# First layer's shift and scale in four column blocks instead of three, weight tiles loaded behind x, half of the squares on ScalarE

### What does this kernel compute?

```python
mod = jax.nn.silu(c) @ w_ada + b_ada                 # w_ada: 2048 x 6144
shift, scale, gate = jnp.split(mod, 3, axis=-1)
h = _rmsnorm(x, g_norm) * (1.0 + scale[:, None, :]) + shift[:, None, :]
cols = jnp.split(h @ w_in, np.cumsum(COL_SIZES)[:-1].tolist(), axis=-1)
```

### What does the change do?

`FIRST_BLOCKS` becomes four blocks of 4 k blocks, so that all 32 pieces are 4 k blocks by 512 columns. The four places of their own are gone, and `raw` holds no pieces: ten places are left, eight in the space of `hh` and `hl`, `xv` and the spare one. The parameters and the first two weight tiles are issued straight behind x, the masks behind piece 15 and behind a wait for the norm's sums, the third tile behind piece 9. ScalarE squares k blocks 8 to 15, into `t1`, `t2` and the space of the levels; VectorE adds four of them to its own sum, and TensorE takes the other four straight into the sum over the partitions (`norm_first`: ten products with ones). TensorE's program of the opening is written anew.

```diff
-FIRST_BLOCKS = ((0, 8), (8, 4), (12, 4))
+FIRST_BLOCKS = ((0, 4), (4, 4), (8, 4), (12, 4))
+ACT_SQUARES = 8
...
-        piece_at = [raw[:, 2 * j:2 * j + 2, :].rearrange("p a b -> p (a b)") for j in range(2)]
-        piece_at += [pieces_t[:, j * D:(j + 1) * D] for j in range(4)]
-        piece_at += [rows_t[:, x:x + D] for x in (0, D, 8 * TOK, 12 * TOK, 24 * TOK, 28 * TOK)]
-        piece_at += [xv[:, 0:D], spare_t[:]]
-        piece_slot = [0, 1, 2, 3, 4, 5, 10, 11, 12, 13, 6, 7, 8, 9, 10, 11, 12, 13, 8, 9, 10, 11, 12, 13, 9, 11, 12, 13, 9, 11, 12, 13]
+        piece_at = [rows_t[:, kb * TOK:kb * TOK + D] for kb in range(0, 2 * KB, 4)] + [xv[:, 0:D], spare_t[:]]
+        piece_slot = [6, 7, 8, 9, 4, 5, 0, 1, 2, 3, 6, 7, 8, 9, 5, 1, 2, 3, 6, 7, 8, 9, 2, 6, 3, 7, 8, 9, 3, 7, 8, 9]
...
+            params(0)
+            first_tiles(0)
             for p in range(FIRST_PIECES):
                 first_piece(p)
-                if p == 5:
-                    params(0)
-                if p == 11:
+                if p == 15:
+                    e.wait_ge(sq_sum, 1)
                     e.dma_start(levf[:, 0:LEVELS * 128], lm_d).then_inc(lm_in, 16)
                 if p == 9:
-                    e.wait_ge(piece_used, 2)
-                    first_tiles(0)
-                if p == 15:
                     load(2, 0, w_in[0].rearrange("(k p) n -> p k n", p=P)[:, :, COLS[KINDS[0]][2]:COLS[KINDS[0]][2] + HD])
...
+            def norm_first():
+
+                e.wait_ge(prm_taken, 2)
+                for kb in range(KB - 4, KB):
+                    e.wait_ge(sq_made, ACT_SQUARES - KB + kb + 1)
+                    for b in range(2):
+                        e.matmul(mx[:, b, 0:HALF], ones, square_of(kb)[:, b * HALF:(b + 1) * HALF], start=(kb == KB - 4), stop=False)
+                e.wait_ge(sq_acc, 2)
+                for b in range(2):
+                    last = e.matmul(mx[:, b, 0:HALF], ones, zw[:, b * HALF:(b + 1) * HALF], start=False, stop=True)
+                last.then_inc(sq_sum, 1)
...
                 if l == 0:
-                    for p in range(16):
+                    params()
+                    for p in range(7):
                         first_piece(p)
-                        if p == 9:
+                        if p == 5:
                             block_columns(0)
-                            params()
-                        if p == 12:
-                            norm(0)
+                    norm_first()
+                    first_piece(7)
                     block_columns(1)
-                    first_piece(16)
+                    first_piece(8)
+                    first_piece(9)
```

On ScalarE and VectorE:

```diff
-                    block_take(0)
                     e.wait_ge(prm_tr, 1)
                     params(1)
-                    for j in range(2):
-                        high(j, 1, j, False)
+                    high(0, 1, 0, False)
+                    e.wait_ge(sct_made, 1)
+                    e.drain()
+                    for kb in range(KB - ACT_SQUARES, KB):
+                        act(square_of(kb), o[:, kb, :], ACT.Square).then_inc(sq_made, 1)
+                    high(1, 1, 1, False)
+                    block_take(0)
                     norm(0)
                     block_take(1)
...
-                    if l == 0 and kb == 2:
+                    if l == 0 and kb == 3:
                         high(2, 2, 0, False)
-                    if l == 0 and kb in (7, 11):
-                        block_take(2 if kb == 7 else 4)
-                        block_take(3 if kb == 7 else 5)
+                    if l == 0 and kb in (3, 7, 11):
+                        block_take(kb // 4 * 2 + 2)
+                        block_take(kb // 4 * 2 + 3)
...
-            for kb in range(KB):
+            for kb in range(KB - ACT_SQUARES):
                 e.wait_ge(xt_taken, kb + 1)
-                square(kb, kb < KB - 1)
-                if kb >= KB - 2:
-                    e.sem_inc(sq_acc, 1)
+                square(kb)
+            for kb in range(KB - ACT_SQUARES, KB - 4):
+                e.wait_ge(sq_made, ACT_SQUARES - KB + kb + 1)
+                tt(zw[:], zw[:], square_of(kb), A_)
+                e.drain()
+            e.sem_inc(sq_acc, 2)
...
-                    e.wait_ge(lm_in, 16)
-                    ts(lmask[:], levf[:, 0:LEVELS * 128], 0.5, None, ALU.is_gt).then_inc(lm_taken, 1)
                     e.wait_ge(prm_taken, 2)
                     add_block(0)
...
+                        if part == 2:
+                            e.wait_ge(lm_in, 16)
+                            ts(lmask[:], levf[:, 0:LEVELS * 128], 0.5, None, ALU.is_gt).then_inc(lm_taken, 1)
                         if part:
                             add_block(2 * part)
```

More of the change, by code:

```diff
@@ L241, in program @@
         c_in, lm_in = sem("c_in"), sem("lm_in")
-        piece_in = [sem(f"piece_in{j}") for j in range(14)]
+        piece_in = [sem(f"piece_in{j}") for j in range(10)]
         piece_used, block_taken, block_tr, mod_made = sem("piece_used"), sem("block_taken"), sem("block_tr"), sem("mod_made")
@@ L348, in piece_of, with square_of @@
         def piece_of(piece):
-            if piece < 16:
-                return 0, piece // 8, piece % 8, 2
-            return 1 + (piece - 16) // 8, piece // 4 % 2, piece % 4, 4
+            return piece // 8, piece // 4 % 2, piece % 4, 4
         def column_block(u):
             first, count = FIRST_BLOCKS[u // 2]
-            pieces = 8 * (u + 1) if u < 2 else 16 + 4 * (u - 1)
-            return first, count, count * P // 4, pieces
+            return first, count, count * P // 4, 4 * (u + 1)
+        def square_of(kb):
+            if kb < KB - 6:
+                return (t1, t2)[kb % 2][:]
+            return levf[:, (kb - KB + 6) * TOK:(kb - KB + 7) * TOK]
         def loads_of(piece):
@@ L890, in _ @@
                 if l == 0:
-                    pair_block(0)
+                    for kb in range(4):
+                        pair_block(kb)
+                    for p in (10, 11):
+                        first_piece(p)
+                    e.wait_ge(lo_done, 3)
+                    third_block(0)
+                    block_columns(2)
+                    for p in range(12, 15):
+                        first_piece(p)
+                        third_block(p - 11)
+                    first_piece(15)
@@ L892, in _ @@
+                    first_piece(16)
+                    block_columns(3)
+                    pair_block(4)
                     first_piece(17)
-                    pair_block(1)
+                    pair_block(5)
                     first_piece(18)
-                    pair_block(2)
+                    pair_block(6)
+                    third_block(4)
                     first_piece(19)
-                    pair_block(3)
+                    pair_block(7)
                     first_piece(20)
-                    e.wait_ge(lo_done, 3)
@@ L900, in _ @@
-                    e.wait_ge(rs_made, 1)
-                    third_block(0)
+                    block_columns(4)
+                    third_block(5)
                     first_piece(21)
-                    pair_block(4)
+                    third_block(6)
                     first_piece(22)
-                    third_block(1)
+                    third_block(7)
                     first_piece(23)
-                    pair_block(5)
-                    third_block(2)
-                    block_columns(2)
@@ L910, in _ @@
-                    block_columns(3)
                     first_piece(24)
-                    pair_block(6)
+                    block_columns(5)
+                    pair_block(8)
                     first_piece(25)
-                    third_block(3)
+                    pair_block(9)
                     first_piece(26)
-                    pair_block(7)
+                    pair_block(10)
                     first_piece(27)
-                    third_block(4)
-                    block_columns(4)
@@ L920, in _ @@
-                    pair_block(8)
+                    pair_block(11)
                     first_piece(28)
-                    pair_block(9)
+                    block_columns(6)
                     first_piece(29)
-                    third_block(5)
                     first_piece(30)
-                    third_block(6)
+                    third_block(8)
                     first_piece(31)
-                    pair_block(10)
-                    block_columns(5)
-                    pair_block(11)
@@ L931, in _ @@
-                    for kb in range(7, 10):
-                        third_block(kb)
+                    third_block(9)
+                    block_columns(7)
+                    third_block(10)
+                    third_block(11)
                     for kb in range(12, KB):
@@ L940, in _ @@
                 if l == 0:
-                    for kb in range(10, KB):
+                    for kb in range(12, KB):
                         last = third_block(kb)
```

7 lines of the change are left out of this document (4 added, 3 removed).

### What did one profiled run look like?

How to read it: one execution, slowest core, us unless ns; L and a number is a source line. 1 busy time by engine, 2 the same in 40 slices (tenths; PEclk the granted TensorE clock), 3 DMA queues, 4 the chain that set the end, 5 groups by cost and what they waited for, 6 DMA issues and landing times.

```text
span 2368.8 us, 50619 instructions
## 1 busy us (share of the span) xinstructions
PE 2311.7 (98%) x21340; PEld 2178.8 (92%) x21340; DVE 1297.6 (55%) x2534; ACT 754.0 (32%) x1218; POOL 933.6 (39%) x668
## 2 busy tenths in 40 slices
PE   5899999999999999999999999999999999999998
PEld 3799999999999999998879999999999999999998
DVE  4455666677775334442127566567777743435444
ACT  2243332333333333421114323333333333334111
POOL 1143433333344344454333333333444333346552
PEclk8899999999999999999999999999999999999999
DMA  9972334454444544467875333354444445444343
GB/s 368 354 220 74 91 92 113 126 141 134 139 133 132 140 124 123 123 197 247 259 227 182 81 97 95 88 150 127 127 127 127 124 139 143 125 122 118 108 117 108
DMA packets 473483, 347.24 MB, mean 147 GB/s; under 512 B 18701, under 2 KB 417513, under 8 KB 471937
## 3 DMA queue, kind: packets, MB, share of 16 engines
q1 hardware_dynamic: 473258, 344.02, 49.6%
HBM read 312.07 MB, written 32.09 MB: 145 GB/s over the span
## 4 chain that ended last, share of the span: by engine, by line
PE 85%; DVE 6%; DMA 2%; DVEq 2%; ACT 2%; issue 1%; SPq 1%; POOL 1%; ACTq 0%; POOLq 0%
PE pj L698 67%; PE mx L704 3%; DVE t L1550 2%; PE mx L1049 2%; PE mx L1075 2%; PE mx L785 1%; DVE dt L1544 1%; PE mx L809 1%; PE mx L1063 1%; PE pj L1180 1%; DMA gate_b<-in_w_ada 1%; PE mx L1027 1%; PE mx L1077 1%; ACT t L1258 1%; PE mx L765 1%
## 5 line engine op out<-in xcount | busy, mean ns | idle before, releaser
L698 PE MATMUL pj<-hh,whi 128*128 128x260 f32 x4928 | 1423.2, 289 | 5.0 <-DVE hl L1550 4.6
L666 POOL TENSOR_TENSOR wlo<-raw,whi 128x512 fp32r<-128x512 f32 x632 | 888.1, 1436 | 1350.0 <-ACT whi L1258 1350.0
L698 PE MATMUL pj<-hl,whi 128*128 128x260 f32 x4928 | 1393.1, 283 | 0.0
L698 PE MATMUL pj<-hh,wlo 128*128 128x260 f32 x4928 | 1392.6, 283 | 0.0
L698 PEld LDWEIGHTS pj<-hh,whi 128*128 128x128 f32 x4928 | 929.7, 189 | 55.6 <-issue 50.4
L698 PEld LDWEIGHTS pj<-hl,whi 128*128 128x128 f32 x4928 | 930.1, 189 | 0.0
L698 PEld LDWEIGHTS pj<-hh,wlo 128*128 128x128 f32 x4928 | 929.0, 189 | 0.0
L1258 ACT ACTIVATE whi<-raw 128x2048 fp32r<-128x2048 f32 x158 | 302.8, 1917 | 249.5 <-PE pj L698 195.9
L1258 ACT ACTIVATE xv<-pj 128x260 f32<-128x260 f32 x188 | 64.8, 383 | 404.2 <-PE pj L698 403.9
L1550 DVE SCALAR_TENSOR_TENSOR o<-pj,mod,t 128x260 f32<-128x260 f32 (+1 forms) x56 | 24.6, 480 | 229.2 <-PE pj L698 213.6
L1258 ACT ACTIVATE t<-t 128x520 f32<-128x520 f32 (+1 forms) x125 | 78.9, 631 | 173.0 <-DVEq L1802 126.4
(11 more groups left out here) (298 smaller groups left out, 2336.6 us busy)
## 6 DMA issues: line engine op xcount, KB each, us to landing
raw<-in_w_in SPq DMA_DIRECT2D x256, 512.0 KB, 5.3
raw<-in_w_out SPq DMA_DIRECT2D x64, 512.0 KB, 5.5
lev<-in_w_ada SPq DMA_DIRECT2D x39, 512.0 KB, 5.7
rows<-in_w_ada SPq DMA_DIRECT2D x16, 1024.0 KB, 12.5
out<-ss SPq DMA_DIRECT2D x32, 512.0 KB
lev<-in_w_ada SPq DMA_DIRECT2D x64, 256.0 KB, 5.3
gate_b<-in_w_ada SPq DMA_DIRECT2D x64, 256.0 KB, 4.8
xv<-in_w_ada SPq DMA_DIRECT2D x25, 512.0 KB, 5.7
```

Source lines behind the costliest of these rows:

```text
L666: last = e.tensor_tensor((wlo_third if t == 2 else wlo[:, par, :])[:, cs], w[:, cs], high_of(t)[:, cs].bitcast(F32), ALU.subtract)
L698: last = e.matmul(pj[:, 2 * par + b, 0:HALF], w[:, par, kb * P:(kb + 1) * P], x[:, kb, b * HALF:(b + 1) * HALF], start=(kb == 0 and m == 0 ...
```

### How long did it take before?

| | us |
|---|---|
| median of 3 runs | 2373.19 (2372.40 to 2374.43) |
| the profiled execution | 2370.66 |
| its span | 2368.8 |
| TensorE busy | 2311.7 (98% of the span) |
| VectorE, ScalarE, GpSimd busy | 1297.6, 754.0, 933.6 |
| first product of h starts | 75.68 |
| pair_block(12) starts | 121.24 |
| by_pass starts (L872) | 131.71 |

### Faster or slower?

Run time stayed within half a per cent, up by 0.38%.

The changed kernel takes 2381.28 us (median of 6 runs, 2379.37 to 2384.84) beside 2372.80 for the kernel before (6 runs, 2371.65 to 2374.43): a ratio of 1.0038, with a 95% interval of 1.0025 to 1.0051. That is slower by about 8.5 us. The profiled execution took 2383.91 us (span 2382.0).

What follows compares the result with a forecast made beforehand. The opening's end was taken to hang on piece 31's landing and a full TensorE. Gaps, lower clock and late ring pieces put pair_block(12) at 127.6 instead of 121.24 us: +6.4 on the 2373.19 median, 2379.6, range 2372.8 to 2386.0.

Steps and rivals of the forecast that it cites:

- +6.4 forecast: Start of pair_block(12) in the first layer's opening: 127.6 us instead of 121.24, and the kernel's end as much later.
- The first h block: First product of h, pair_block(0): at 55.9 us instead of 75.7, a head start of 20 us for TensorE.
- The squares: Ahead of the norm: ScalarE's eight squares take 5.2 us, hidden by 6 us of slack; ten norm products take 6.0.
- Where it goes: TensorE's walk after pair_block(0): 4.0 us gaps ahead of pair_block(4), at 80.4 us, and of pair_block(8), at 104.8.
- The clock: Behind each of the two new gaps: TensorE's clock falls, adding 1.7 us each (0 to 1.7).
- rival (c): Lower clock also at the norm, first pair blocks and pair blocks 12 to 15: +12.4 us, 2385.6; chance 0.19.
- The ring: Last pieces, ten slots: piece 29 waits for piece 25's use at 109.1 us; piece 31 lands at 121.5.
- Supply: DMA queue: 2 KB runs go at 385 GB/s instead of 410, costing 2.6 us; piece 31 lands at 116.0, against 114.2.
- rival (b): Ring never binds: last piece lands by supply at 116.0, pair_block(12) at 122.1, +0.9 us, 2374.1; chance 0.13.
- Other waits: SP's waits for low(0) and the norm's sums: nothing; VectorE's mask compare: nothing, or 1.5 us if late.
- what the mark moves, the kernel's end moves: From the start of pair_block(12) on: its shift passes unchanged to the fourth tile and the kernel's end.

Runs made afterwards that it cites:

- after_3: The changed kernel, unaltered, in its third profile: norm 6.54 us, pair_block(0) at 57.87 us, fourth tile at 138.70 us.
- e2_clock: Changed kernel with sixteen unread products ahead of pair_block(4) and again ahead of pair_block(8); ratio to the kernel before 1.0028.
- e9_early: Changed kernel with 20 unread products, four behind each of pieces 1, 2, 4, 5 and 6; ratio to the kernel before 1.0044.
- e1_fill: Changed kernel with TensorE's opening reordered so that work not needing the new block fills the gaps; ratio to the kernel before 1.0021.
- e8_both: Changed kernel with work moved into the gaps ahead of pair_block(4) and pair_block(8), plus 16 unread products in each; ratio to the kernel before 1.0030.
- e7_runs: Kernel before with pieces 0 to 15 each loaded as two transfers of 512 columns, 2 KB runs instead of 4 KB; ratio 1.0009.
- e3_slots: Changed kernel with two more places, pieces 28 and 29 going to the halves of `raw`; ratio to the kernel before 1.0035.
- e5_no_act_squares: Changed kernel with all sixteen squares on VectorE again and the norm as four products; ratio to the kernel before 1.0038.

### Why was the prediction right?

The forecast was 2379.6 us, slower, in a range of 2372.8 to 2386.0; 2381.28 came. At the fourth tile the +6.4 forecast met +6.33, in part by luck, and the rest was not foreseen. Point by point:

*The first h block* held, with two small errors against each other: 55.9 predicted, 55.75 measured, with the norm shorter than the 6.0 us taken (4.65) but begun at 44.55 instead of 43.5; in after_3, where the norm took 6.54, pair_block(0) came at 57.87. The squares were hidden. ScalarE's eight squares took 4.3 us, 0.54 to 0.58 each, less than the 0.64 taken, and no reload of a table shows between them. ScalarE's timeline:

```profile
30.97 1.16 ACT L1277 ACTIVATE t<-o 128x520 f32<-128x520 f32 x2
32.04 3.25 ACT L1277 ACTIVATE lev<-o 128x520 f32<-128x520 f32 x6
```

*Where it goes* held: gaps of 4.0 us ahead of pair_block(4) and pair_block(8), at 80.69 and 104.92 for the 80.4 and 104.8 predicted. The reason is the one given: `block_columns` stands right ahead of the pair block that needs it, and VectorE's chain lies bare between them.

*The clock* held as a term (e2_clock), and its size is near the 1.7 taken: 1.3 us on pair_block(4) and 0.7 on the piece behind it (1.70 for 1.01) at the first gap, 0.8 and 0.8 at the second (2.45 and 1.77). What I left out is the third gap, 2.5 us ahead of pair_block(12): it slows pair blocks 12 to 15 by 1.3 to 1.5 us (7.42, 7.39 and 7.55 for 6.08) in the three profiles. I had it only in rival (c). (That rival's ground was misread: its row has TensorE idle for half of the time, 3.03 of 6.00 us busy, not for two thirds.)

*The ring* was only one of two reasons, and mis-sized. The queue did run dry where I said, and piece 29 was issued at 109.21 for the 109.1 predicted. But with an empty queue it landed 5.1 us after its issue (114.31) instead of the 7.0 taken, piece 31 landed at 120.12 instead of 121.5 (at 121.45 in e9_early), and TensorE came to it at 120.13 by its walk anyway. So the step "lands at 121.5, and pair_block(12) at 127.6" is 1.35 us too late, and the 1.34 us of the third gap's clock make it up: the fourth tile was predicted at 138.1 and came at 138.04. Two errors cancelled.

*Supply* was mis-sized: with a better walk, piece 31 comes at 117.6 to 118.0 (e1_fill, e2_clock, e8_both), and in e7_runs, with the run length alone, 3.1 us late, where I had 116.0 and 1.8 late. So rival (b), in which the ring never binds, was priced too low at +0.9. With the queue full to the last piece (e3_slots) piece 31 lands at 117.71, 3.5 us later than before; so about 3 us of the 6.3 are, by estimate, the runs of 2 KB, and none of the orders tried gets them back. The rest, some 3 us, is TensorE's walk and its clock.

*Other waits* were rightly put at nothing. SP's waits of the changed kernel up to 64 us, when it issues the third tile and the masks (total, times, longest):

```profile
SPq L442 <- PE mx L777: 4.8, 5, 2.5
```

They are all waits of pieces for their places; none for a low part or for the norm's sums stands there.

*Not foreseen:* the 1.5 us between 161 and 218 us. With the opening they make 8.2 to 8.8 us at 268 us in the three profiles, and the medians differ by 8.5. So in the changed kernel what the opening loses does come out at the end, as the prediction took it; its "what the mark moves, the kernel's end moves" left out the 1.5 us behind it.

### What carries over to other kernels?

A head start of 20 us for an engine is worth nothing if a later mark waits for a supply that has become slower; price the last transfer's landing first, then see whether the engine's walk can meet it. Look in a hand-written order for each pair "make the operand, use the operand": the bare chain between them costs its length and, behind it, the lower clock, which the order can hide by moving work that is ready in between. When two bounds meet at the end, an experiment that removes one of them shows no gain; remove each alone, and then both, before calling either harmless.

### What did the runs show that I had not expected?

TensorE's clock fell to 0.50 behind gaps of 4.0 us in every profile of the changed kernel, and behind the 2.5 us gap ahead of pair_block(12) too, but not in e9_early, e5_no_act_squares and e2_clock, where the same gap came 2.5 us long and the pair blocks took 6.08. The same norm ran at full clock or for the most part at half clock in executions of the same program (3.77 and 5.66 us for 16 records). VectorE's products and sums take 2.3 times as long beside GpSimd's low parts (1.60 for 0.70 us), and GpSimd's 1.3 times. TensorE paused about 1 us at a fixed place of its program, and that place moved by exactly as many records as were put ahead of it (40 and 64).
